# New load order, gelus inside the first up projection, and later transfers in a hybrid encoder block

## The chip, the cores and the metric

The program runs on all 8 cores of one Trainium2 chip, two of the 16 sequences on each core, without talk between cores. The metric is the device time of the slowest core in microseconds. The profile shows one execution on its slowest core, core 0.

## What is computed

One encoder block on x of 16 x 2048 tokens, 1024 wide, in float32:

```
h = rms_norm(x)
lru_x, lru_gate, q, k, v = split(h @ w_in)          # 5 x 512 columns
a = gelu(lru_gate) * rg_lru(causal_conv4(lru_x))    # a scan over tokens
b = rms_norm((softmax1 - lam * softmax2) @ v)       # 4 heads, two maps each, block-causal
x = x + concat(a, b) @ w_out
gate, val = split(rms_norm(x) @ w_up)               # 2 x 3072 columns
x = x + (gelu(causal_conv3(gate)) * val) @ w_down
out = rms_norm(x)
```

## The kernel before, in words

Each core's 4096 tokens are cut into 8 groups of 512, four tiles of 128 tokens each. A group goes through stages, which are functions in the code: N (norm and transposition of x into hT), then the five input projections G (gate, with gelu), L (the LRU with its conv, eight activations per channel block and a scan), Q, K, V; B (attention, per head scores, exponentials, product with V, `finish_head`); C (output projection, residual, second norm); F1 (gate half of the up projection, conv), F2 (gelu of 4 channel blocks at a time, value half of the up projection, product), F3 (down projection, residual, last norm, output). All matmuls take bf16 and accumulate in float32.

Weights come in slabs of 512 x 512: 10 for w_in, 4 for w_out, 24 for w_up, 12 for w_down. `load_slab` (L761) reads a slab the first time as float32 from the weights and casts it to bf16 on the way (1 MB read, 512 KB landed); such casts go out on POOL's queue (L774). The bf16 slab is then written to a copy in device memory, `wslab`, from SP's queue (L780), and every later use reads that copy, again from SP's queue (L787). Sixteen slabs, the second halves of w_up from its third pair and of w_down, are called LATE: they are cast in group 0 and once more in group 1, and written back only in group 1. The input slabs' write-backs are held until the last input slab has landed (`held`, L1289). Slabs live in ringA (4 slots: input and output projections), ringF (5 slots and, in group 0, two more in the unused half of Va), and some first uses in fixed places (aT, Va, xf). Group 0's up and down slabs wait for `b_gate`, a small memset on POOL (L935) that itself waits until the unused half of Va is free. x is loaded into xr, 5 slots, by `load_x` (L658): for groups 0 and 1 from POOL's queue, for the rest from SP's. The group's x is loaded twice, for N and again for the residual in C (L1165). The block called stage, with LRU's small weights, comes at L673, the parameters with the attention bias at L676.

The order of the work is not written out by hand. A list scheduler in the kernel's Python (`Sched.schedule`, L170) gives each engine and each of the two DMA queues its order ahead of time. Every node has readiness, worked out from assumed durations, and a priority. Of the nodes that could start earliest the lowest priority number goes first. `behind` and `soft` make a node come after another in that order; they emit no wait. The waits on the chip come from the buffers alone (`_deps`). Two groups overlap: while group g is in its F stages, attention and LRU of group g+1 are put in the gaps. The priorities are set by `paced` from the tables PAR (input projections), FR (steady groups) and FR0 (group 0), L1270 to 1272; QP (L666) gives the order of the first loads.

ACT holds one table of functions at a time, exponentials and logarithms or gelu. The scheduler counts 1.4 us for a change, and 6 us while work of the current visit (a set of gelus that belong together) is left:

```
tt = t + (6.0 if left.get(cur_visit, 0) else 1.4)
```

The functions that the change touches:

## Time and profile before

| | |
|---|---|
| time, median of 3 runs | 1797.96 us (1789.45 to 1798.74) |
| the profiled execution: time, span | 1788.6 us, 1786.4 us |
| PE busy, share of the span | 1687.2 us, 94% |
| DVE, ACT, POOL busy | 1193.3, 1029.6, 394.6 us |
| spans of the 8 cores | 1772.0 to 1786.4 us |

Busy time of PE holds pipelined matmuls, also those at half clock, so 94% is not 94% of what PE could do. The granted clock is the share of full speed; full speed is 2.4 GHz, and the only other level is 1.2 GHz, so a mean of 0.56 is a mixture of both. The DMA share is the mean busy share of the 16 DMA engines of the core, by the packets' times; where packets overlap it is a little above 1.

### The profile page before, as it was taken

To read this page: it belongs to the slowest core of one execution; us is meant where nothing else is said; L and a number is where in the kernel's file an instruction comes from. 1 tells how busy PE (TensorE), PEld (TensorE's weight loads), DVE (VectorE), ACT (ScalarE), POOL (GpSimd) and SP (SyncE) were. 2 spreads that over 40 slices of the span, in tenths; PEclk is the share of its full clock that TensorE was granted. 3 is DMA by queue.
4 is the path that set the end of the run, shared out by engine and by line. 5 is a ranking of instruction groups with operands and counts; after the bars stand their busy time and mean duration, and the time that the engine had idled before them with its cause. 6 is when DMAs were issued, how large, how long until landed. Compare 5 with 4: busy or idle time off the path is not lost.

```text
span 1786.4 us, 35258 instructions; the slowest of 8 cores (1772.0 to 1786.4 us)
## 1 busy us (share of the span) xinstructions
PE 1687.2 (94%) x11456; PEld 853.4 (48%) x11456; DVE 1193.3 (67%) x2024; ACT 1029.6 (58%) x1393; POOL 394.6 (22%) x660
## 2 busy tenths in 40 slices
PE   6958989989889999999999999999999999999997
PEld 3424444445434555544444445445554555544443
DVE  3579964477662785828975497736967288665834
ACT  4577761367632687725853578536875468932711
POOL 3143622022120221202411152102311013220300
PEclk9968999999999999999999999999999999999999
DMA  9999869647887634437745555536545345543743
GB/s 197 233 227 220 163 154 196 199 130 167 214 210 190 235 132 150 168 116 244 236 157 182 166 174 204 177 131 202 179 164 190 118 151 169 179 156 128 259 142 130
DMA packets 112643, 318.70 MB, mean 178 GB/s; under 512 B 9680, under 2 KB 43728, under 8 KB 112464
## 3 DMA queue, kind: packets, MB, share of 16 engines
q1 hardware_dynamic: 75312, 273.33, 45.8%
q0 software_dynamic: 37152, 43.13, 16.0%
q8 instruction: 95, 1.56, 0.4%
q14 instruction: 84, 0.69, 0.1%
HBM read 291.25 MB, written 59.77 MB: 197 GB/s over the span
## 4 chain that ended last, share of the span: by engine, by line
PE 73%; DMA 14%; DVE 4%; issue 4%; ACT 2%; POOL 1%; DVEq 0%; SPq 0%; POOLq 0%; ACTq 0%
PE pb L854 39%; PE pb L872 23%; PE pb L1096 6%; DMA ringF<-w_up 4%; PE pb L1054 3%; DMA ringA<-wslab 2%; DMA ringF<-w_down 2%; DMA xr<-x 1%; DMA prm<-params 1%; PE pb L821 1%; DMA ringF<-wslab 1%; DMA ringA<-w_in 1%; DVE aT L961 1%; DMA wslab<-Va 1%; DVE facc L961 1%
## 5 line engine op out<-in xcount | busy, mean ns | idle before, releaser
L854 PE MATMUL pb<-hT,ringF 128*128 128x512 bf16 x2896 | 672.2, 380 | 15.4 <-DMA ringF<-w_up 6.2
L854 PEld LDWEIGHTS pb<-hT,ringF 128*128 128x128 bf16 x2896 | 272.1, 98 | 328.1 <-issue 29.7
L872 PE MATMUL pb<-ringF,aT 128*128 128x512 bf16 x1472 | 339.3, 381 | 7.5 <-DMA ringF<-w_down 4.7
L1083 ACT ACTIVATE PT<-pb,prm 128x1024 bf16<-128x1024 f32 (+1 forms) x288 | 294.9, 1061 | 81.3 <-DVE pb L1076 41.3
L840 POOL TENSOR_TENSOR sm<-sm 128x1 f32<-128x1 f32 (+1 forms) x120 | 93.6, 783 | 635.1 <-DVE sm L837 613.9
L1231 DVE TENSOR_TENSOR xf<-pb,xf 128x512 f32<-128x512 f32 x192 | 132.1, 689 | 149.4 <-PE pb L872 148.1
L872 PEld LDWEIGHTS pb<-ringF,aT 128*128 128x128 bf16 x1472 | 141.3, 98 | 175.4 <-issue 16.2
L854 PE MATMUL pb<-hT,ringA 128*128 128x512 bf16 x832 | 197.3, 380 | 6.4 <-DMA ringA<-wslab 3.7
L1216 DVE TENSOR_TENSOR aT<-pb,aT 128x512 bf16<-128x512 f32 x192 | 130.5, 686 | 84.1 <-PE pb L854 80.0
L1096 PE MATMUL pb<-Va,PT 128*128 128x129 bf16 x2176 | 176.1, 223 | 4.6 <-DVE acp L889 2.4
L1096 PEld LDWEIGHTS pb<-Va,PT 128*128 128x128 bf16 x2176 | 145.6, 99 | 71.8 <-issue 23.0
L961 DVE SCALAR_TENSOR_TENSOR facc<-raw,prm,facc 128x512 f32<-128x512 f32 x192 | 143.6, 753 | 24.5 <-ACT facc L955 14.3
L961 DVE SCALAR_TENSOR_TENSOR aT<-raw,prm,facc 128x512 bf16<-128x512 f32 x192 | 145.4, 765 | 4.2 <-DVE facc L956 0.2
L1076 DVE TENSOR_TENSOR pb<-pb,prm 128x512 f32<-128x512 f32 (+1 forms) x152 | 89.2, 596 | 73.9 <-PE pb L1054 73.1
L955 ACT ACTIVATE facc<-raw,prm 128x512 f32<-128x512 f32 x145 | 117.8, 813 | 23.4 <-DVE raw L944 4.7
L854 PEld LDWEIGHTS pb<-hT,ringA 128*128 128x128 bf16 x832 | 78.5, 98 | 97.2 <-issue 11.1
L944 ACT ACTIVATE raw<-pb 128x512 f32<-128x512 f32 x149 | 88.6, 595 | 55.3 <-PE pb L854 30.1
L1241 ACT ACTIVATE hb<-xf 128x1024 bf16<-128x1024 f32 x26 | 27.4, 1055 | 146.8 <-DVE xf L1231 139.7
L800 ACT ACTIVATE hb<-xr 128x1024 bf16<-128x1024 f32 x48 | 50.6, 1055 | 102.1 <-DMA xr<-x 51.4
L872 PE MATMUL pb<-ringA,mixT 128*128 128x512 bf16 x448 | 106.0, 379 | 3.5 <-DMA ringA<-wslab 3.1
L1054 PE MATMUL pb<-qT,KT 64*128 64x128 bf16 x2176 | 87.1, 219 | 14.3 <-ACT PT L1083 14.2
L1207 ACT ACTIVATE aT<-aT 128x2048 bf16<-128x2048 bf16 x48 | 89.8, 1910 | 0.1
(137 smaller groups left out, 1874.4 us busy)
## 6 DMA issues: line engine op xcount, KB each, us to landing
ringF<-wslab SPq DMA_DIRECT2D x236, 512.0 KB, 4.6
ringA<-wslab SPq DMA_DIRECT2D x88, 512.0 KB, 5.0
xr<-x SPq DMA_DIRECT2D x50, 512.0 KB, 6.8
x<-xr SPq DMA_DIRECT2D x32, 512.0 KB, 4.4
xf<-x SPq DMA_DIRECT2D x32, 512.0 KB, 11.7
out<-xf SPq DMA_DIRECT2D x32, 512.0 KB, 4.5
wslab<-ringF SPq DMA_DIRECT2D x28, 512.0 KB, 6.4
ringF<-w_up POOLq DMA_DIRECT2D x23, 512.0 KB, 10.1
```

The lines of the kernel that those rows point to most:

```text
L840: op("pool", 1.0, lambda e: e.tensor_tensor(out=smv(rsn, 0, n), in0=smv(ssn, 0, n), in1=smv("mhalf").to_broadcast([128, n]), op=ALU.pow), ...
L854: last = e.matmul(bank(p), lhsT=w[:, kk, cc * 128:(cc + 1) * 128], rhs=src[:, hf * 4 + kk, :], start=(hf == 0 and kk == 0), stop=(hf == 1 ...
L872: last = e.matmul(bank(p), lhsT=src[:, k0 + hf * 4 + kk, t * 128:(t + 1) * 128], rhs=w[:, kk, :], start=(hf == 0 and kk == 0), stop=(hf == ...
L955: return e.activation(out=o, in_=i, func=AF.Identity, scale=w_ap[:, n:n + 1], bias=b_ap)
L961: nd = op("dve", dve_us(512, ptr=1), lambda e, k=k, last=last: e.scalar_tensor_tensor(out=out if last else tile[:, v.s, :], in0=raw[:, r_. ...
L1054: last = e.matmul(psum[:, s.s + c, k * 128:(k + 1) * 128], lhsT=KT[c * 64:(c + 1) * 64, j // NT, h, (j % NT) * 128:(j % NT + 1) * 128], rh ...
L1076: op("dve", dve_us(2 * wn), lambda e, s=s, lo=k * 128, wn=wn, bias_ap=bias_ap: e.tensor_tensor(out=psum[:, s.s:s.s + 2, lo:lo + wn], in0=p ...
L1083: last_exp = op("act", act_us(2 * wid, ptr=1), lambda e, s=s, pt=pt, wid=wid, h=h: e.activation(out=PT[:, pt.s, :, 0:wid], in_=psum[:, s.s ...
L1096: last = e.matmul(psum[:, acc.s, c * 130:c * 130 + 129], lhsT=PT[:, pt.s, c, k * 128:(k + 1) * 128], rhs=Va[:, j, h, 0:129], start=(j == 0 ...
L1207: op("act", act_us(2048, "sb"), lambda e, k=k: e.activation(out=aT[:, 4 * k:4 * k + 4, :], in_=aT[:, 4 * k:4 * k + 4, :], func=AF.Gelu_app ...
L1216: op("dve", dve_us(512), lambda e, p=p, fc=fc: e.tensor_tensor(out=aT[:, fc, :], in0=bank(p), in1=aT[:, fc, :], op=ALU.mult), reads=[p], w ...
L1231: return e.tensor_tensor(out=xs, in0=bank(p), in1=xs, op=ALU.add)
```

## The change

The first loads are put in another order: gate, LRU, Q, V, K, with the stage block and x of group 1 ahead of the Q slabs and the bias parameters last. The projections follow the same order. In group 0 the gelus of F2 move into F1, each after the conv of its channel blocks and some blocks on, under a visit of their own, and the copy of a later block out of PSUM is put behind the last such gelu. Write-backs of LATE slabs get a tag, `wb2`, for which the scheduler adds 6 us to the readiness. Group 1's first up slabs from the copy, and the x loads of group 1's output projection, are put behind group 0's last down slab. The tables of priorities are replaced.

```
--- before.py
+++ after.py
@@ -23,6 +23,7 @@
 
 SEM = 0.10
 WIN = 3.4133
+LAG = {"wb2": 6.0}
 PART = {"sp": 0.62, "pool": 0.38}
 RATE = {"ldw": 262e3, "ldx": 308e3, "prm": 290e3, "stg": 220e3}
 TAIL = {"pe": 0.17, "act": 0.13, "dve": 0.10, "pool": 0.12}
@@ -89,7 +90,7 @@
 
 class Node:
     __slots__ = ("i", "alts", "fn", "reads", "writes", "preds", "succs", "npred", "pri", "tab", "vts", "dma",
-                 "fin", "eng", "ready", "tag", "opens", "visit", "stg", "soft", "npv")
+                 "fin", "eng", "ready", "tag", "opens", "visit", "stg", "soft", "npv", "lag")
 
 
 class Sched:
@@ -130,6 +131,7 @@
         n.tag = tag
         n.visit = visit
         n.stg = ""
+        n.lag = LAG.get(tag, 0.0)
         n.soft = set()
         n.preds.update(m.i for m in behind)
         for b in n.reads:
@@ -226,7 +228,7 @@
                 fe = free[e]
                 cb = None
                 for n in av:
-                    t = n.ready + slack.get(e, 0.0)
+                    t = n.ready + slack.get(e, 0.0) + n.lag
                     if t < fe:
                         t = fe
                     if n.dma and e == "pool" and len(gone8) >= 8 and gone8[-8] > t:
@@ -663,7 +665,7 @@
 
         node({"sp": 0.1}, lambda e: e.dma_start(out=prm[:, 0:nsmall], in_=par_d[:, 0:nsmall]), writes=[b_prm],
              dma=nsmall * 512, tag="prm", pri=-9)
-        FIRST = ["x00", "s00", "x01", "s01", "x02", "x03", "s10", "s11", "s20", "s21", "prm", "x10", "x11", "x12", "x13", "s30", "s31", "stg", "s40", "s41"]
+        FIRST = ["x00", "s00", "x01", "s01", "x02", "x03", "s10", "s11", "stg", "x10", "x11", "x12", "x13", "s20", "s21", "s30", "s31", "s40", "s41", "prm"]
         QP = {k: -20 + 0.1 * i for i, k in enumerate(FIRST)}
         x0 = [load_x(x_d, 0, t, xr, P_xr, pri=QP["x0%d" % t] if t else -30) for t in range(NT)]
         stg_v = lambda: xf[:, stg_vt.s:stg_vt.s + 2, :].rearrange("p a b -> p (a b)")
@@ -778,14 +780,15 @@
                 if uses[key] == (2 if late else 1):
                     def wb(more=(), pri=pri):
                         node({"sp": 0.1}, lambda e: e.dma_start(out=wsl_d[si], in_=ap()), reads=bufs + ([b_early] if early else []) + list(more),
-                             writes=[b_slabd[si]], dma=524288, pri=pri, tag="wb")
+                             writes=[b_slabd[si]], dma=524288, pri=pri, tag="wb2" if late else "wb")
                     if now[0] < 0:
                         held.append(wb)
                     else:
                         wb()
             else:
                 n = node({"sp": 0.1}, lambda e: e.dma_start(out=ap(), in_=wsl_d[si]), reads=[b_slabd[si]] + ([b_gate] if early else []),
-                         writes=bufs, dma=524288, pri=pri, tag="ld", soft=fifo)
+                         writes=bufs, dma=524288, pri=pri, tag="ld", soft=fifo,
+                         behind=[last_dn[0]] if now[0] == 1 and key[0] == "up" and key[1] < 3 else [])
             chain[line] = (n,)
             return Slab(bufs + ([b_early] if early else []), n, lambda: ap().rearrange("p (kk c) -> p kk c", kk=4))
 
@@ -934,7 +937,7 @@
         def stage_gate(gi):
             op("pool", 0.3, lambda e: e.memset(smv("gate"), 0.0), writes=[b_gate] + b_V[8:16])
 
-        def conv_in(p, n, halo, b_halo):
+        def conv_in(p, n, halo, b_halo, behind=()):
 
             r_ = VT(P_raw)
             node(HALO, lambda e: e.tensor_copy(out=raw[:, r_.s, 3 - n:3], in_=halo), reads=[b_halo], writes=[r_], tag="halo",
@@ -943,7 +946,7 @@
                 o = raw[:, r_.s, 3:3 + G]
                 return e.activation(out=o, in_=bank(p), func=AF.Copy) if e is nc.scalar else e.tensor_copy(out=o, in_=bank(p))
 
-            node({"act": act_us(512), "dve": dve_us(512)}, f, reads=[p], writes=[r_], tag="raw")
+            node({"act": act_us(512), "dve": dve_us(512)}, f, reads=[p], writes=[r_], tag="raw", behind=behind)
             node(HALO, lambda e: e.tensor_copy(out=halo, in_=raw[:, r_.s, 3 + G - n:3 + G]), reads=[r_], writes=[b_halo],
                tag="halo")
             return r_
@@ -1162,7 +1165,7 @@
             home = (P_xf, lambda i: xfb[:, i, :]) if gi == 0 else (P_A, ringA_)
             sl = [[load_slab(("out", c2, hf), *home, pr) for hf in range(2)] for c2 in range(2)]
             for t in range(NT):
-                v = load_x(x_d, gi, t, xr, P_xr, behind=behind)
+                v = load_x(x_d, gi, t, xr, P_xr, behind=list(behind) + ([last_dn[0]] if gi == 1 else []))
                 for c2 in range(2):
                     p = mm_tm(sl[c2], t, mixT, b_mix, soft=[v.ld])
 
@@ -1185,29 +1188,35 @@
             if first:
                 op("pool", 0.6, lambda e: e.memset(fhalo[:], 0.0), writes=b_fhalo)
             cur = None
-            units, convs = [], []
+            units, convs, glu = [], [], []
             for fc in range(24):
                 if fc % 4 == 0:
                     home = (P_xf, xfb_) if gi == 0 and fc // 4 in XF1 else (P_F, ringF_)
                     cur = [load_slab(("up", fc // 4, hf), *home, pr) for hf in range(2)]
                 p = mm_fm(cur, fc % 4, hT2, b_hT2, after=[b_aT[fc]])
                 units.append(p.pe)
-                r_ = conv_in(p, 2, fhalo[:, fc, :], b_fhalo[fc])
+                r_ = conv_in(p, 2, fhalo[:, fc, :], b_fhalo[fc], glu[-1:])
                 a_ = VT(P_fa)
                 n = conv(r_, 2, facc, a_, fw[:, fc, :], pv("fcb", fc, fc + 1), aT[:, fc, :], b_aT[fc])
                 convs.append(n)
+                if gi == 0 and (fc % 4 == 2 or fc == 23) and fc > 4:
+                    glu.append(gelu((fc - 3) // 4, "f0"))
+                if gi == 0 and fc == 23 and len(glu) < 6:
+                    glu.append(gelu(5, "f0"))
             return units, convs
+
+        def gelu(k, visit, **kw):
+            return op("act", act_us(2048, "sb"), lambda e: e.activation(
+                out=aT[:, 4 * k:4 * k + 4, :], in_=aT[:, 4 * k:4 * k + 4, :], func=AF.Gelu_apprx_tanh),
+                      writes=b_aT[4 * k:4 * k + 4], tab="G", tag="gelu", visit=visit, **kw)
 
         def stage_F2(gi, convs, visit):
             pr = S_.pri
             if gi == 0:
                 node({"sp": 0.1}, lambda e: e.dma_start(out=prm[:, ngfb:npar], in_=par_d[:, ngfb:npar]), writes=[b_gfb],
                      dma=(npar - ngfb) * 512, tag="prm", behind=[convs[4]])
-            for k in range(6):
-                op("act", act_us(2048, "sb"), lambda e, k=k: e.activation(
-                    out=aT[:, 4 * k:4 * k + 4, :], in_=aT[:, 4 * k:4 * k + 4, :], func=AF.Gelu_apprx_tanh),
-                   reads=[], writes=b_aT[4 * k:4 * k + 4], tab="G", tag="gelu", behind=[convs[19]] if gi + 1 < ngrp else [],
-                   visit=visit)
+            for k in range(6 if gi else 0):
+                gelu(k, visit, behind=[convs[19]] if gi + 1 < ngrp else [])
             for fc in range(24):
                 if fc % 4 == 0:
                     home = (P_xf, xfb_) if gi == 0 and fc // 4 in XF2 else (P_F, ringF_)
@@ -1217,12 +1226,15 @@
                                                                              op=ALU.mult),
                    reads=[p], writes=[b_aT[fc]], tag="val")
 
+        last_dn = {}
+
         def stage_F3(gi, gates):
             pr = S_.pri
             vx = [load_x(x1_d, gi, t, xf, P_xf, reads=[b_x1[gi][t]], soft=gates[-1:]) for t in range(NT)]
             for c2 in range(2):
                 for ks in range(3):
                     sl = [load_slab(("dn", c2 * 3 + ks, hf), P_F, ringF_, pr) for hf in range(2)]
+                    last_dn[gi] = sl[1].ld
                     for t in range(NT):
                         p = mm_tm(sl, t, aT, b_aT[ks * 8:ks * 8 + 8], k0=ks * 8, tag="dn", soft=[vx[t].ld])
 
@@ -1266,10 +1278,10 @@
                 cum += n.alts.get("pe", 0.0)
             return out
 
-        ORDER = (4, 3, 2, 1, 0)
-        PAR = dict(WB=-3.900, V1=-7.000, Q1=-5.000, K1=-6.000, G1=-4.000, L1=-0.990, B0=-5.700, B0l=3.629, C0=-4.500, L0=-4.000, LL=1.200, L1l=1.200)
-        FR = dict(N=(-0.474, -0.469), A=(-0.225, -0.075), F1=(-0.034, 0.330), G=(0.276, 0.351), F2=(0.391, 0.683), F3=(0.690, 1.033), L=(0.428, 0.622), B=(-0.160, 0.466), C=(0.756, 0.947))
-        FR0 = dict(N=(-0.237, -0.208), A=(0.028, 0.292), F1=(0.059, 0.198), F2=(0.622, 0.914), F3=(0.976, 1.124), B=(-0.125, 0.778), C=(1.305, 1.538))
+        ORDER = (1, 0, 2, 4, 3)
+        PAR = dict(WB=-6.663, V1=-0.328, Q1=-0.529, K1=-1.467, G1=-6.378, L1=-0.697, B0=-3.813, B0l=2.000, C0=-2.900, L0=-9.143, LL=1.165, L1l=1.422)
+        FR = dict(N=(-0.474, -0.469), A=(-0.265, -0.071), F1=(-0.029, 0.330), G=(0.222, 0.346), F2=(0.437, 0.729), F3=(0.649, 1.033), L=(0.467, 0.661), B=(-0.160, 0.466), C=(0.756, 0.947))
+        FR0 = dict(N=(-0.437, -0.408), A=(-0.158, 0.106), F1=(0.058, 0.197), F2=(0.622, 0.894), F3=(0.982, 1.130), B=(-0.038, 0.840), C=(1.305, 1.538))
         paced(-9, 0, 0.9, stage_N, 0)
         paced(-9, 0.9, 1, stage_N, 1)
         for k, c in enumerate(ORDER):
```

## Rows read from the trace of the kernel before

**Rows 1.** Busy time, clock, DMA share by stretch; (x) counts instructions.

```profile
0.00:28.00 28.00, 12.88 (x62) 5.89 (x63) 6.98 (x13) 13.01 (x25) 10.33 (x23) 1.00 0.96 174
28.00:103.00 75.00, 71.13 (x454) 34.88 (x451) 41.69 (x76) 44.27 (x77) 14.97 (x24) 1.00 1.09 236
103.00:148.00 45.00, 21.72 (x173) 13.40 (x174) 39.36 (x67) 31.85 (x51) 23.82 (x29) 0.56 1.06 215
148.00:168.00 20.00, 18.56 (x134) 9.44 (x132) 18.17 (x33) 12.51 (x19) 8.20 (x11) 0.97 0.95 232
168.00:228.00 60.00, 56.78 (x341) 27.00 (x342) 57.58 (x96) 49.45 (x79) 31.50 (x52) 1.00 0.90 172
228.00:240.00 12.00, 7.29 (x24) 2.62 (x23) 10.13 (x19) 11.99 (x7) 2.56 (x2) 0.76 0.40 130
240.00:300.00 60.00, 59.91 (x456) 31.64 (x455) 33.48 (x58) 21.34 (x26) 13.32 (x18) 0.99 0.95 185
300.00:328.00 28.00, 26.52 (x123) 11.82 (x121) 9.69 (x14) 0.00 (x0) 2.23 (x3) 1.00 1.06 221
...
372.00:560.00 188.00, 170.78 (x1125) 86.13 (x1123) 124.12 (x212) 105.03 (x136) 41.88 (x75) 0.95 0.78 193
560.00:1700.00 1140.00, 1122.92 (x7852) 572.99 (x7850) 787.07 (x1337) 705.99 (x938) 235.93 (x412) 1.00 0.51 173
```

**Rows 2.** Waits of PE, 100 to 160 us: total, times, longest.

```profile
PE pb L1054 <- ACT PT L1083: 12.7, 3, 7.4
```

**Rows 3.** PE in order of time: start, length, line, operation, idle before.

```profile
38.96 0.62 PE L1054 MATMUL pb<-qT,KT 64*128 64x128 bf16 x16
...
147.74 10.29 PE L872 MATMUL pb<-xf,mixT 128*128 128x512 bf16 x44
...
182.43 12.43 PE L854 MATMUL pb<-hT,ringF 128*128 128x512 bf16 x56
...
235.40 4.85 PE L854 MATMUL pb<-hT,xf 128*128 128x512 bf16 x11 [4.71 <-DVE aT L1216]
```

**Rows 4.** ACT in order of time.

```profile
92.24 0.69 ACT L996 ACTIVATE thr<-pb,sm 128x512 f32<-128x512 f32 x1
...
227.84 1.28 ACT L1207 ACT_TABLE_LOAD   x1
229.14 10.91 ACT L1207 ACTIVATE aT<-aT 128x2048 bf16<-128x2048 bf16 x6
240.07 1.28 ACT L1083 ACT_TABLE_LOAD   x1
```

**Rows 5.** DVE in order of time.

```profile
143.77 1.25 DVE L1020 TENSOR_TENSOR_SCAN la<-thr,thi 128x512 f32<-128x512 f32 x1 [0.17 <-DVE thi L1016]
```

**Rows 6.** POOL in order of time, its DMA issues among it.

```profile
79.08 0.10 POOL L935 MEMSET sm<- 128x1 f32 x1 [15.77 <-DMA wslab<-Va]
...
131.35 0.58 POOL L660 DMA_DIRECT2D xr<-x  x1 [2.37 <-ACT thi L996]
...
251.94 2.23 POOL L660 DMA_DIRECT2D xr<-x  x4
```

**Rows 7.** DMA issues, 79 to 168 us: count, size, median us to landing.

```profile
xr<-x POOLq DMA_DIRECT2D x3, 512.0 KB, 33.9
```

**Rows 8.** The chain of waits, start and length.

```profile
309.05 19.12 DMA ringF<-w_down
...
328.31 3.61 PE pb L872 x16
```

**Rows 9.** SP's DMA issues in order of time.

```profile
58.46 1.11 SPq L780 DMA_DIRECT2D wslab<-aT  x2
```

**Rows 10.** Page, part 3: packets, MB, share of 16 engines.

```profile
q1 hardware_dynamic: 75312, 273.33, 45.8%
```

**Rows 11.** Waits of SP's queue, 372 to 560 us.

```profile
SPq L420 <- DMA ringF<-w_up: 69.3, 10, 9.8
```

**Rows 12.** DMA issues, 372 to 560 us.

```profile
wslab<-ringF SPq DMA_DIRECT2D x16, 512.0 KB, 3.8
```


## What I expect of the change

> **What bounds the kernel now.** I read the table of stages first: PE busy, granted clock and DMA share of each stretch [rows 1]. From 560 to 1700 us PE is busy for 1122.92 of 1140 us at a granted clock of 1.00, so nothing large can be won there. The losses lie ahead of it. From 103 to 148 us PE is busy for 21.72 of 45 us, and the granted clock is 0.56: most of that stretch is granted 1.2 GHz, after PE had stood waiting. From 228 to 240 it is busy for 7.29 of 12, and from 372 to 560 for 170.78 of 188. The DMA column says something else about the same time: the share is 1.06 to 1.09 from 28 to 148 us, 0.90 from 168 to 228 and 0.40 from 228 to 240. The start is a race between loading every weight once and having work ready for what has landed.
>
> What PE wants at 103 to 148 is in the waits: 12.7 us for exponentials of the attention, the longest 7.4 [rows 2]. The order of events shows why there is nothing else to do. Attention of group 0 has its first score matmul at 38.96 us, because V, K and Q come first; the output projection of group 0 starts only at 147.74, and the first long run of up projection matmuls at 182.43 [rows 3]. The output projection needs the LRU half too, whose first sigmoid runs at 92.24 [rows 4] and whose last scan runs at 143.77 [rows 5]. It also needs x again: three of these loads go out on POOL's queue, the last at 131.35 [rows 6], and land after 33.9 us at the median, so at about 165 [rows 7]. So LRU coming last, and x behind it, make the hole.
>
> The chain of waits then ends the stage of group 0 on a transfer: the last w_down slab is on its way from 309.05 to 328.2, and PE goes on at 328.31 [rows 8]. Group 0 is finished when the last weight has landed and been used.
>
> **Part by part: the order of the input slabs and x early.** Gate and LRU slabs first, the stage block (LRU's gate weights) right after, x of group 1 before the Q, V and K slabs. No transfer is added; ten casts, seven x loads, stage and the bias parameters change places on POOL's queue. The parameters, now last, are wanted by the first bias addition only, after the first scores. LRU of group 0 took 143.77 + 1.25 - 92.24 = 52.8 us from its first sigmoid; if that begins near 45 us, it ends near 98. Attention can't begin before the K slabs, now last: the write-backs, which wait for the last input slab, go out from 58.46 [rows 9], so first scores at about 62, some 23 us later than 38.96. I expect the output projection at 110 to 120 and the up projection near 150, each about 30 us earlier. The price: the gate needs all four x tiles where V took them one by one, so V's 32 matmuls in the first 28 us move behind: 32 x 0.222 = 7.1 us of PE (12.43 us for 56 matmuls [rows 3]). DVE has room to take LRU earlier, 41.69 of 75 us busy from 28 to 103 [rows 1].
>
> Two bounds hold for what the earlier start is worth at the end of group 0. By PE: the idle time from 103 to 328 is 23.28 + 1.44 + 3.22 + 4.71 + 0.09 + 1.48 = 34.2 us, and the work done at half clock another 12.5 (clock 0.56 means 0.88 of the stretch at 1.2 GHz, so 21.72 x 0.88 / 2 = 9.6; the 0.97, 0.76 and 0.99 stretches give 0.6, 1.7 and 0.6). 46.7 less the 7.1 is 40, rounded: no more can be won here. By DMA: share times length, summed to 328 us, is 26.9 + 81.8 + 47.7 + 19.0 + 54.0 + 4.8 + 57.0 + 29.7 = 320.9 us; at the 1.09 of 28 to 103 throughout it would be done at 294, 34 us earlier. Not all comes back, since ring slots are freed by PE and DVE: I take half, **-17**, with 0 and -34 as ends.
>
> **Loads delayed.** The four x loads of group 1's output projection, issued at 251.94 on POOL among the w_up casts [rows 6], move behind the last w_down load, and so do the first reloads of group 1's up slabs from the bf16 copies, four of which can go out ahead of that slab's landing. That is eight transfers of 512 KB. The SP queue moved 273.33 MB in 45.8% of 1786.4 us [rows 10], so 1.57 us each, 12.5 in all, over 1.09: **-11.5** for the last w_down slab. Behind the moved issues on SP stand group 1's later loads; what is late next is x for group 1's output projection, which has the Q, K and V projections of group 2 ahead of it as cover (96 matmuls, 21 us at the rate of [rows 3]). If that cover is gone, one landing of some 7 us is open: bounds -11.5 and -4.5.
>
> **Gelus inside the up projection.** Six gelus are moved, none is added. Today they stand in one block: table load at 227.84, gelus from 229.14 for 10.91 us, table load at 240.07 [rows 4], and PE waits 4.71 us for the first gated product [rows 3]. That wait is part of the 34.2 us above, so I don't count it again. What is added are table loads: the row shows 1.28 us each, two per separate visit. The code holds exponentials back by 6 us while gelus of the visit are left, so I take two visits more, 5.1 us of ACT, at nothing on the path: ACT is busy for 49.45 + 11.99 = 61.4 of 72 us from 168 to 240, so 10.6 are free. With five visits more it is 12.8, and the cover is gone. The rule against this part is in the Trainium skill, ScalarE: Activation LUTs, section "Table sets: the hidden batching unit": finish all calls of one set before switching. Its section "What ACT_TABLE_LOAD costs" adds a drain of 1.38 us to the 1.28 us load; the trace agrees with the load, and shows no drain at this switch, since the gelu begins 1.30 us after the load began. By the price of that Trainium skill page five more visits would be 26.6 us rather than 12.8.
>
> **Late write-backs.** Each of 16 slabs that are cast twice gets its write-back placed 6 us later in the order. No wait is emitted; only SP's queue order changes. From 372 to 560 SP waits 69.3 us in 10 waits on casts, up to 9.8 [rows 11], with reloads queued behind. PE's idle time there is 17.2 us. Ends: -17 if all of it was this, and +43 (the fifth rival). I take **-3**, nearest to nothing, since most of these waits have other reloads already in the ring. The new priorities elsewhere I take at 0, between -17 (all idle time of 560 to 1700) and the same lost again.
>
> **The sum.** -17 - 11.5 - 3 = -31.5, rounded -31. The profiled execution took 1788.6 us (span 1786.4), so it would take 1757.6. The median of the runs is 1797.96, 9.4 above it, with one run at 1789.45; I put the -31 against the median: 1767. Of this kernel a measurement can tell about 0.5% (9 us) from no change.
>
> **Rivals.** (1) *DVE and ACT take over*, 0.15. From 103 to 240 DVE is busy for 39.36 + 18.17 + 57.58 + 10.13 = 125.2 of 137 us. If LRU's work doesn't get ahead of 103, all that can close is 11.8 us: 1786. The gelus' table loads point the same way: ACT would be full as well. For: 96% in the stretch of the up projection. Against: 33 us of DVE unused before 103. By the Trainium skill's batching rule (ScalarE: Activation LUTs, "Table sets: the hidden batching unit") ACT would fill up in this way.
>
> (2) *The hole is refilled by a wait for w_up*, 0.13, so that the change does not do what its order says. The up projection's casts of group 0 wait for a gate that POOL passes at 79.08, after 15.77 us on a write-back of a Va slab [rows 6]; the write-backs still wait for the last input slab, so the gate may not move, and the casts land when they did. Then only the delayed loads count, less the 7.1 us of V's matmuls: -4, so 1794, no difference that can be told.
>
> (3) *All of it comes back*, 0.14: -40 by PE's bound, and -10 of the 17.2 us in group 1, so 1748.
>
> (4) *Attention's chain is late*, slower, 0.07. Group 0's attention took from 38.96 to the output projection at 147.74, 109 us. If that is its own length and not waiting for LRU, starting 23 us later puts the output projection at 171, and with the -3 the time is 1818. It decides if the last head ends after 148 us. Against it: DVE was idle for 33 us in the first part of it.
>
> (5) *Late write-backs hold ring slots*, slower, 0.05. A write-back lands after 3.8 us [rows 12]. A slab pair feeds PE for 32 matmuls, 7.1 us; 6 + 3.8 is 2.7 more, and over 16 slabs 43 us. With the -28.5 of the start that gives 1812, if every one of them reaches PE. It decides from the point where group 1's casts wait for write-backs rather than for PE, and it passes the gain when two thirds of them do.
>
> **How the numbers follow.** The forecast keeps 0.46, its own range 1755 to 1780. Faster by over 0.5% (below 1789) are the forecast, (3) and nearly all of (1): 0.73. Within 0.5%: (2) and the rest of (1): 0.15. Slower: (4), (5): 0.12. The range leaves out the slower cases and a little below (3): 1740 to 1800.
>
> **What would show it.** The stretch 103 to 148 should have PE above 0.8 busy and a clock near 1.00; LRU's first sigmoid near 45 us; the output projection's first matmul at 110 to 120; the last w_down slab landed near 300; no block of six gelus, and four to eight more table loads at most. Wrong would be: first w_up matmul not before 170; PE waiting over 15 us in total for w_up casts between 100 and 200; or over 20 us of idle time between 372 and 560.

## The result, and the profile after

The changed kernel takes 1784.38 us (median of 9 runs), the kernel before 1795.64 (9 runs of the same series). The ratio is 0.9939, interval 0.9923 to 0.9955: 11 us faster, where 31 were forecast. Medians here and below are over all runs; ratios leave out the runs in which the cores of a die showed a lower clock, so they are the numbers to compare. The profiled execution took 1784.38 us, its span is 1782.8. Lines of the code move by 2 or 3 (L854 is now L857, L872 L875, L1171 L1174).

The table of stages of the changed kernel, core 0 (columns as in [rows 1]):

```profile
28.00:103.00 75.00, 73.74 (x437) 34.90 (x445) 52.40 (x94) 59.94 (x105) 24.22 (x34) 1.00 1.08 242
103.00:148.00 45.00, 32.76 (x238) 19.06 (x241) 39.84 (x70) 33.58 (x54) 21.36 (x25) 0.77 1.03 207
148.00:168.00 20.00, 16.39 (x114) 9.25 (x114) 12.05 (x20) 7.16 (x10) 4.75 (x7) 0.90 1.08 228
168.00:228.00 60.00, 55.79 (x294) 26.62 (x299) 55.83 (x95) 41.85 (x52) 30.74 (x52) 0.92 0.94 177
228.00:240.00 12.00, 11.84 (x99) 6.53 (x99) 6.37 (x13) 9.15 (x10) 1.54 (x2) 1.00 0.74 200
...
372.00:560.00 188.00, 170.79 (x1099) 85.51 (x1119) 115.45 (x200) 106.53 (x138) 47.62 (x72) 0.96 0.76 191
```

The hole of 103 to 148 us is half closed: PE 32.76 us busy instead of 21.72 [rows 1], the clock 0.77 instead of 0.56. The wait in front of the value half, 4.71 us [rows 3], is gone from 228 to 240.

PE of the changed kernel in order of time, the events of [rows 3]:

```profile
26.27 7.54 PE L857 MATMUL pb<-hT,ringA 128*128 128x512 bf16 x23 [1.48 <-DVE raw L943]
...
70.01 0.62 PE L1057 MATMUL pb<-qT,KT 64*128 64x128 bf16 x16
...
142.18 0.38 PE L1147 MATMUL pb<-ident,ob 128*128 128x128 bf16 x4 [1.66 <-DVE ob L1139]
...
143.87 10.90 PE L875 MATMUL pb<-xf,mixT 128*128 128x512 bf16 x43 [0.48 <-DMA xr<-x]
...
174.37 15.66 PE L857 MATMUL pb<-hT,ringF 128*128 128x512 bf16 x62 [0.99 <-DVE hT L828]
```

Attention of group 0 starts 31 us later than before (70.01, not 38.96) and its last head is transposed at 142.18. So the output projection starts only 3.9 us earlier, the long run of up projection matmuls 8.1 (over the 8 cores, the first up projection matmul comes at 170.4 us at the median instead of 179.8). The end of attention hardly moved at all; the same transposition of the last head in the kernel before:

```profile
141.10 0.38 PE L1144 MATMUL pb<-ident,ob 128*128 128x128 bf16 x4 [1.63 <-DVE sm L837]
```

LRU did what was expected; the first sigmoid and, on DVE, group 0's last scan:

```profile
37.78 0.66 ACT L999 ACTIVATE thr<-pb,sm 128x512 f32<-128x512 f32 x1
```

```profile
95.62 1.21 DVE L1023 TENSOR_TENSOR_SCAN la<-thr,thi 128x512 f32<-128x512 f32 x1
```

What the up projection then waits for stands in the chain of waits of the changed kernel, 95 to 185 us (start, length, what):

```profile
124.84 37.84 DMA xr<-x
163.68 0.56 POOL sm L843
164.57 0.69 DVE xr L1174
...
172.62 1.24 DVE hT L828
173.86 0.51 issue
174.37 4.98 PE pb L857 x15
```

In this stretch the chain is one load for 37.84 us: the last x tile of group 0's output projection. In the kernel before, the chain from 125 to 175 us goes through DVE, ACT, POOL and PE, with no transfer in it (ahead of that it waits for a w_up cast, from 82.14 to 124.69). POOL shows why the load goes out at 124.84:

```profile
101.76 0.10 POOL L938 MEMSET sm<- 128x1 f32 x1 [2.06 <-PE pb L857]
...
119.15 0.74 POOL L776 DMA_DIRECT2D ringF<-w_up  x1 [4.69 <-DMA ringF<-w_up]
120.69 0.82 POOL L989 CAST xcb<-xc 128x512 bf16<-128x512 f32 x1 [0.79 <-DVE xc L964]
121.48 1.57 POOL L843 TENSOR_TENSOR sm<-sm 128x1 f32<-128x1 f32 x2
123.86 1.02 POOL L843 TENSOR_TENSOR sm<-sm 128x4 f32<-128x4 f32 x1 [0.81 <-DVE sm L840]
124.84 0.60 POOL L662 DMA_DIRECT2D xr<-x  x1
```

A cast waits 4.69 us for an earlier cast to land, and behind it stand the reciprocal roots (L843) of group 2's input norm. Until these are done, group 2's last x tile keeps its slot of xr, which the load needs. The 4.69 us are not a wait for a ring slot, and not all waits come from the buffers, as the part on the kernel before says: `_emit_node` gives POOL's transfers eight semaphores in turn (`dpool`, L109), so each issue also waits for the landing of the one eight before it. The cast at 119.15 is the tenth issue since 103.01, and the second cast's write-back starts at 118.7. No run changed that number of semaphores.

In the later groups PE waits longer for casts of slabs: from 372 to 560 us 10.7 us at the median of the cores, 6.7 before. Core 5, PE's waits from 372 to 560 us, in the kernel before and the changed one:

```profile
PE pb L872 <- DMA ringF<-w_down: 5.3, 2, 2.8
PE pb L854 <- DMA ringF<-w_up: 3.2, 1, 3.2
```

```profile
PE pb L857 <- DMA ringF<-w_up: 6.6, 2, 6.0
PE pb L875 <- DMA ringF<-w_down: 6.6, 2, 4.8
```

From here on "x1 of group 1" is the time at which the last store of group 1's x1 goes out (the end of its output projection), median of the 8 cores of the profiled execution: 373.5 us before, 355.2 after. So 18.3 us were there by then, of which the slowest core's time keeps 11.

### The profile page after: what moved, and what is told of

The parts are those of the page before. It is cut to its first block, busy times and chain, and to the rows that moved or that the text cites. A ratio compares the mean times of both kernels' runs of the same rounds, so it can differ in the third digit from the quotient of the medians.

```text
span 1782.8 us, 34962 instructions; the slowest of 8 cores (1756.3 to 1782.8 us)
## 1 busy us (share of the span) xinstructions
PE 1669.4 (94%) x11244; PEld 854.5 (48%) x11456; DVE 1193.2 (67%) x2022; ACT 1013.2 (57%) x1374; POOL 408.3 (23%) x681
## 4 chain that ended last, share of the span: by engine, by line
PE 70%; DMA 9%; issue 7%; DVE 7%; ACT 4%; POOL 2%; DVEq 0%; ACTq 0%; POOLq 0%; SPq 0%
PE pb L857 36%; PE pb L875 23%; PE pb L1099 5%; DMA xr<-x 4%; PE pb L1057 3%; DMA ringA<-wslab 3%; DVE aT L964 1%; DMA ringF<-w_down 1%; PE pb L824 1%; DMA ringF<-w_up 1%; ACT raw L947 1%; DVE facc L964 1%; ACT PT L1086 1%; POOL raw L943 1%; ACT facc L958 1%
## 5 line engine op out<-in xcount | busy, mean ns | idle before, releaser
L857 PE MATMUL pb<-hT,ringF 128*128 128x512 bf16 x2800 | 665.2, 381 | 23.5 <-DMA ringF<-w_up 6.7
L857 PEld LDWEIGHTS pb<-hT,ringF 128*128 128x128 bf16 x2896 | 273.3, 98 | 332.4 <-issue 32.5
L875 PE MATMUL pb<-ringF,aT 128*128 128x512 bf16 x1432 | 340.2, 381 | 10.6 <-DMA ringF<-w_down 7.7
L843 POOL TENSOR_TENSOR sm<-sm 128x1 f32<-128x1 f32 (+1 forms) x120 | 93.8, 784 | 623.8 <-DVE sm L840 617.0
L875 PEld LDWEIGHTS pb<-ringF,aT 128*128 128x128 bf16 x1472 | 141.7, 98 | 174.4 <-issue 16.3
L857 PE MATMUL pb<-hT,ringA 128*128 128x512 bf16 x801 | 195.8, 387 | 7.3 <-DMA ringA<-wslab 2.6
L1099 PEld LDWEIGHTS pb<-Va,PT 128*128 128x128 bf16 x2176 | 146.8, 99 | 67.8 <-issue 16.7
L964 DVE SCALAR_TENSOR_TENSOR facc<-raw,prm,facc 128x512 f32<-128x512 f32 x192 | 143.2, 753 | 21.9 <-ACT facc L958 13.4
L803 ACT ACTIVATE hb<-xr 128x1024 bf16<-128x1024 f32 x53 | 55.9, 1054 | 139.7 <-DVE xr L1174 59.8
L857 PEld LDWEIGHTS pb<-hT,ringA 128*128 128x128 bf16 x832 | 79.8, 99 | 99.9 <-issue 14.5
L958 ACT ACTIVATE facc<-raw,prm 128x512 f32<-128x512 f32 x138 | 112.3, 814 | 21.6 <-DVE raw L947 5.5
L875 PE MATMUL pb<-ringA,mixT 128*128 128x512 bf16 x432 | 104.9, 379 | 9.2 <-DMA ringA<-wslab 7.8
L950 POOL COPY fhalo<-raw 128x2 f32<-128x2 f32 x140 | 64.2, 459 | 171.4 <-ACT raw L947 100.4
L1174 DVE TENSOR_TENSOR xr<-pb,xr 128x512 f32<-128x512 f32 x64 | 44.1, 690 | 85.8 <-PE pb L875 73.3
```

Source lines behind the costliest of these rows:

```text
L843: op("pool", 1.0, lambda e: e.tensor_tensor(out=smv(rsn, 0, n), in0=smv(ssn, 0, n), in1=smv("mhalf").to_broadcast([128, n]), op=ALU.pow), ...
L857: last = e.matmul(bank(p), lhsT=w[:, kk, cc * 128:(cc + 1) * 128], rhs=src[:, hf * 4 + kk, :], start=(hf == 0 and kk == 0), stop=(hf == 1 ...
L875: last = e.matmul(bank(p), lhsT=src[:, k0 + hf * 4 + kk, t * 128:(t + 1) * 128], rhs=w[:, kk, :], start=(hf == 0 and kk == 0), stop=(hf == ...
L950: node(HALO, lambda e: e.tensor_copy(out=halo, in_=raw[:, r_.s, 3 + G - n:3 + G]), reads=[r_], writes=[b_halo], tag="halo")
L958: return e.activation(out=o, in_=i, func=AF.Identity, scale=w_ap[:, n:n + 1], bias=b_ap)
L964: nd = op("dve", dve_us(512, ptr=1), lambda e, k=k, last=last: e.scalar_tensor_tensor(out=out if last else tile[:, v.s, :], in0=raw[:, r_. ...
```

## The experiments

The kernel before ran beside each of these on the same chip (its medians are 1786.16 to 1795.35 us), so ratios are what compares across experiments. The changed kernel's ratio is 0.9939.

**1. The new order, without it and alone.** Old `ORDER`, `FIRST`, `PAR`, `FR`, `FR0` in the changed kernel; and these five, new, in the kernel before.

```
a_old_order: ORDER = (4, 3, 2, 1, 0) ...   b_new_order: ORDER = (1, 0, 2, 4, 3) ...
```

> The kernel after with the old order of the input slabs, the old list of first loads and the old tables of priorities; the gelus in the up projection, the delayed write-backs and the delayed loads stay. Theory 1 (the gain comes from the new order, by way of an earlier end of group 0's output projection): the output projection of group 0 starts at 147 us again and the ratio to before is 0.998 to 1.001. Theory 2 (the delayed transfers and the moved gelus carry the gain, as the -11.5 of the prediction says): the ratio stays near 0.994.

> The kernel before with the new order of the input slabs, the new list of first loads and the new tables alone; gelus in F2, no delay of write-backs or loads. Theory 1: 0.993 to 0.996, nearly all of the gain. Theory 2: 0.998 or more.

Measured: 1798.59 us, ratio 1.0034 (1.0017 to 1.0051), and 1792.83, 0.9993 (0.9977 to 1.0009). Neither half is faster alone; x1 of group 1 is at 373.9 and 365.8.

**2. The gelus back in F2; the lag off.**

```
-                if gi == 0 and (fc % 4 == 2 or fc == 23) and fc > 4:
+                if False:
...
-            for k in range(6 if gi else 0):
+            for k in range(6):
```

> The kernel after with group 0's six gelus back in F2, in one block behind conv 19. If the gelus inside the up projection close the gap that stood before the first gated product (4.7 us idle, and 1.7 us of work at half clock after it), the gap returns and the ratio goes up by 0.003 to 0.004, to about 0.997. If their table loads cost what the gap cost, there are fewer table loads and the ratio stays at 0.994.

```
-LAG = {"wb2": 6.0}
+LAG = {"wb2": 0.0}
```

> The kernel after with the 6 us of the write-backs of twice-cast slabs set to 0. If the delay frees SP's queue for reloads (the -3 of the prediction), the ratio goes up by 0.001 to 0.002. If late write-backs hold ring slots (the fifth rival), group 1 gets shorter without it and the ratio falls to 0.990 or less. If neither, no difference beyond the interval.

Measured: 1790.69, 0.9985 (0.9969 to 1.0000), and 1784.59, 0.9951 (0.9930 to 0.9971). Moving the gelus is worth 0.46%, 8 us, with x1 of group 1 at 363.8 without it. PE's idle time from 168 to 240 us, median of the cores, is 8.2 us with the gelus in one block and 2.3 in the changed kernel. The lag is worth nothing that can be told.

**3. Is the hole full of other groups' work?** The matmuls of group 1's LRU, or the x loads of group 2's input norm, put behind group 0's output projection.

```
+        for n in l1n:
+            if n.tag == "mm": n.preds.add(c0n.i)      # a_l1_late: c0n is C(0)'s last residual addition
...
-  load_x(x_d, gi, t, xr, P_xr, after= ...
+  load_x(x_d, gi, t, xr, P_xr, behind=[c0x_[0]] if gi == 2 else [], after= ...      # a_n2_late
```

> The kernel after with the LRU projections of group 1 put behind group 0's last residual addition in the scheduler's order, so that no LRU work of group 1 shares DVE, ACT and POOL with group 0's attention (in the kernel after three of its four channel blocks run from 97 to 142 us). Theory A (group 0's attention is last, and is slowed by a full DVE and ACT): the output projection of group 0 starts 10 to 20 us before 143.9. Theory B (the x loads for its residual are what it waits for): it stays at 142 to 145. The time: if the start gain is kept, ratio to before 0.988; if the LRU work only moves into the up projection, where DVE is as full, 0.994 to 0.998.

> The kernel after with the x loads of group 2's first norm put behind the x loads of group 0's output projection. Theory B: the residual's x lands by 100 us rather than at 143, and the output projection of group 0 starts 10 to 20 us earlier. Theory A: only the norm's own share of ACT and DVE leaves the attention (4 tiles, 1.06 + 1.15 us of ACT and 1.22 of DVE each, 14 us over two engines), so it starts at most 7 us earlier; the ratio stays within 0.003 of 0.994.

Measured: 1792.32, 0.9980 (0.9968 to 0.9992), and 1812.04, 1.0093 (1.0071 to 1.0116). With LRU of group 1 away the last head of group 0 comes at 135.2 us instead of 142.1, the last x load goes out at 110.5 instead of 124.7, and the up projection starts at 161.2 instead of 170.4 (medians of the cores). But the work comes back in the up projection (10.5 us of idle time from 168 to 228, median of the cores, against 2.3). With group 2's x late, ACT meets it in its own order, with the attention behind it:

```profile
144.17 1.06 ACT L803 ACTIVATE hb<-xr 128x1024 bf16<-128x1024 f32 x1 [5.96 <-DMA xr<-x]
```

**4. Does the start wait for w_up?** Gate slabs in Va and Q slabs in aT, so that the gate on POOL opens before group 1's Q projection.

```
-  ("in", 1, 0): Fixed(b_aT[8:12], aT...), ("in", 2, 0): Fixed(b_V[8:12], slabF[NRF]) ...
+  ("in", 2, 0): Fixed(b_aT[8:12], aT...), ("in", 1, 0): Fixed(b_V[8:12], slabF[NRF]) ...
```

> The kernel after with the gate slabs in the unused half of Va and the Q slabs in aT, the reverse of the kernel after. Va is then free once both groups' gates are done, and POOL passes the gate for the w_up casts some 25 us before 101.8. The prediction's second rival (the hole is refilled by a wait for w_up): PE is freed earlier and the ratio falls to 0.985 or less. If w_up is not what PE waits for, as the lack of any such wait from 100 to 300 us says, the ratio stays within 0.003 of 0.994.

Measured: 1800.82, 1.0027 (1.0009 to 1.0045). The casts go out from 67.98 us, not 103, and the output projection starts at 158.40, later. An x load waits on POOL for a cast: it is the eleventh issue since 67.98, and the third, a cast on its way from 69.51 to 119.32, has to land first. The root stands behind it, DVE behind that, then PE. The chain of waits and the three engines of this kernel:

```profile
69.51 49.81 DMA ringF<-w_up
```

```profile
119.90 0.54 POOL L662 DMA_DIRECT2D xr<-x  x1 [7.62 <-DMA ringF<-w_up]
120.46 1.05 POOL L843 TENSOR_TENSOR sm<-sm 128x4 f32<-128x4 f32 x1
```

```profile
121.61 0.70 DVE L1139 TENSOR_TENSOR ob<-acp,sm 128x512 bf16<-128x512 f32 x1 [6.22 <-POOL sm L843]
```

```profile
122.57 0.59 PE L1147 MATMUL pb<-ident,ob 128*128 128x128 bf16 x4 [8.07 <-DVE ob L1139]
```

**5. The new priorities of groups 1 to 7.** The old FR table in the changed kernel, then single entries of it, and the new one in the kernel before.

```
 new: A=(-0.265, -0.071) G=(0.222, 0.346) F2=(0.437, 0.729) F3=(0.649, 1.033) L=(0.467, 0.661)
 old: A=(-0.225, -0.075) G=(0.276, 0.351) F2=(0.391, 0.683) F3=(0.690, 1.033) L=(0.428, 0.622)
 a_old_fr all old; a_old_f23 F2, F3; a_old_a A; a_old_gl G, L; b_new_fr: before, all new
```

> The kernel after with the old table of priorities of the steady groups (FR) alone; group 0's table and all else stay. Between the third output projection and the end the kernel after takes 966.8 us at the median of the cores, the kernel before 962.1. If the new table costs that, the ratio falls by 0.002 to 0.003, to about 0.991, and that stretch is back at 962. If it is the later start into the same order that costs it, no difference.

> The changed kernel with two entries of its FR table set back: F2 (gated product) and F3 (down projection), whose windows overlap by 0.08 in the new table and don't in the old one; A, F1, G and L stay new. If the overlap is what costs the 11.7 us that the whole old table gives back, about 1774, and group 3 to the end (x1 stored of group 3 to the last output) takes 961 us rather than 967 at the median. Rival: the shift of the attention and of the gate (A from -0.225 to -0.265, G, L) is what costs, so 1784 as in the changed kernel. Halfway, 1779, would leave both at work.

> The kernel before with the new FR table and nothing else. If the new table costs by itself, about the 11.7 us that setting it back gave on the changed kernel: 1807. If it costs only together with the new order of the input slabs or the gelus in the up projection, 1795 within 5 us. If it was made for the old order, faster: 1788.

> The changed kernel with one entry of its FR table set back: A (Q, K, V and gate projections of the group after next, from -0.265 to -0.225). If the earlier start of these projections is what costs in groups 1 to 7, close to the 1772.7 of the whole old table, with group 3's x1 to the last output at 961 us at the median of the cores. If G and L are what costs, 1784.

> The changed kernel with two entries of its FR table set back: G (gate product of the next group, 0.222 to 0.276) and L (LRU of the next group, 0.467 to 0.428), so that the LRU of the next group begins earlier, under the gated product. If that is what costs, close to 1772.7; if the A entry is, 1784. If neither this nor A alone comes below 1779, the cost is not in one entry but in how they lie to each other.

Measured: all old 1772.69, 0.9884 (0.9865 to 0.9903), clear of both kernels. F2 and F3 alone 1789.00, 0.9968 (0.9954 to 0.9981), no gain. A alone 1780.34, 0.9926 (0.9898 to 0.9953), not told from the changed kernel. G and L alone 1774.52, 0.9884 (0.9846 to 0.9922): these two are the cost. New in the kernel before 1804.02, 1.0056 (1.0034 to 1.0077), so the table costs some 10 us on either order. It shows in the slowest cores, most of all: the three of the changed kernel with the longest spans, and the same of the kernel with old G and L (span, clock):

```profile
core 0: 1782.8 us, clock 0.982
...
core 5: 1777.1 us, clock 0.987
core 6: 1775.4 us, clock 0.985
```

```profile
core 0: 1767.8 us, clock 0.990
...
core 5: 1769.3 us, clock 0.989
core 6: 1768.2 us, clock 0.989
```

PE's waits of core 5 with old G and L, 372 to 560 us:

```profile
PE pb L857 <- DMA ringF<-w_up: 4.5, 3, 2.2
...
PE pb L875 <- DMA ringF<-w_down: 2.2, 2, 2.0
```

That is 6.7 us where the changed kernel has 13.2, and it holds for the other cores: at the median of the eight, 6.4 us instead of 10.7. From 328 to 1720 us this core's PE waits 26.5 us for transfers in the changed kernel, and 16.7 here. Why a later LRU makes the casts of group 1 late wasn't tried.

**6. The order with the old table, and the terms of the delayed transfers.** The kernel before with new `ORDER`, `FIRST`, `PAR`, `FR0` alone; then a_old_fr without the two holds (the `behind` terms that delay transfers), and with the lag off (edit as in 2).

```
-                         behind=[last_dn[0]] if now[0] == 1 and key[0] == "up" and key[1] < 3 else [])
+                         behind=[])
...
-                v = load_x(x_d, gi, t, xr, P_xr, behind=list(behind) + ([last_dn[0]] if gi == 1 else []))
+                v = load_x(x_d, gi, t, xr, P_xr, behind=list(behind))
```

> The kernel before with the new order of the input slabs, its x loads, its priorities of the start (ORDER, FIRST, PAR, FR0) and nothing else: the FR table of groups 1 to 7 stays old, the gelus stay in one block, no lag, no holds. Theory: the costs add up. The same kernel with the new FR table took 0.9993 of the time before, and that table costs 0.56% alone on the kernel before: 0.9937, so 1784 against 1795. The prediction's term for this part alone was -17 us: 1778. Rival, the order brings something only together with the gelus in the up projection: 0.998 to 1.000, 1792 or more.

> The changed kernel with the old FR table, and with both holds taken out: the four x loads of group 1's output projection and the first reloads of group 1's up slabs no longer wait for the last w_down load. The prediction's term of -11.5 us says these eight transfers then stand ahead of the last w_down slab again and cost 11.5 us: 1784 against 1772.7, the x1 stored of group 1 at about 369 us. My theory now says that group 0 ends at PE's pace and never waits for a w_down cast, so the holds hide behind nothing: 1772.7 within 4 us, and the x1 stored of group 1 at 358 within 3 us, with PE's waits for w_down from 220 to 330 us below 3 us. A rival on the other side: without the holds x is there earlier for group 1 and it gains some 5 us: 1768.

> The changed kernel with the old FR table, and with the 6 us lag of late write-backs set to 0. The prediction's term says 3 us slower: 1776. On the changed kernel itself the lag made no difference that could be told (1784.59 against 1784.38), so theory: 1772.7 within 4 us. Rival, the lag orders the SP queue so that reloads of group 1 come sooner, and the new FR table had covered that up: 1780 or more, with PE's idle time from 372 to 560 us back from 11.7 to 14 or more (median of the cores).

Measured: 1786.38, 0.9957 (0.9931 to 0.9984), so the order is worth 8 us (3 to 12 by the interval), not 17. Without the holds 1781.38, 0.9918 (0.9894 to 0.9942): some 6 us slower than a_old_fr, with intervals that just overlap. So a gain of the holds in the whole time is likely but not shown; x1 of group 1, where the term was to show, is at 357.3 against 357.9. With the lag off 1777.74, 0.9908 (0.9877 to 0.9939), not told from a_old_fr; PE's idle time from 372 to 560 is 10.5 against 11.7 us, no return to 14.

**7. Does the last x load hold the up projection?** In a_old_fr, group 0's x loads for the output projection go by SP (`d_x_sp`); group 2's roots go to ACT (`d_rstd_act`); both (`d_both`).

```
-  {"pool": 1.0} if src_d is x_d and gi < 2 and (gi, t) != (0, 0) ...
+  {"pool": 1.0} if src_d is x_d and gi < 2 and (gi, t) != (0, 0) and (gi or "pri" in kw) ...
...
-            if rsn[:4] == "rsn1" and now[0] < 2:
+            if rsn[:4] == "rsn1" and now[0] < 3:
```

> The changed kernel with the old FR table, and with the three x loads of group 0's output projection that POOL issues among the w_up casts (the last at 124.9 us, landing 36 to 38 us later) issued by SP instead; every engine's other work keeps its place but for a few rows. The chain of waits of the changed kernel runs from 124.8 to 162.7 us on this last load and on to the up projection at 174.4. If that landing is what the start now hangs on, the last residual addition of group 0 comes at 145 to 160 instead of 162.8, the up projection before 168, and the x1 stored of group 1 some 4 to 8 us earlier than 358: 1766 to 1769. If the DVE and ACT work of the same stretch sets the up projection anyway, the load lands early and nothing moves: 1772.7 within 4. On the other side: SP's queue holds the load behind a write-back that waits for a w_up cast, so it lands no earlier and the copies behind it are late too: 1778.

> The changed kernel with the old FR table, and with the reciprocal root of group 2's input norm done on ACT (logarithm and exponential of one value a row, as groups 0 and 1 have it) instead of POOL, where it stands behind a cast that waits 4.7 us for its ring slot. The last x load of group 0's output projection waits for the slot of group 2's last x tile, which is read 10 us after its sum of squares because of that. If POOL's queue is what delays it, the load goes out at about 115 rather than 124.9, lands near 150, and the gain is 4 to 8 us: 1766 to 1769. If not: 1772.7 within 4. On the other side, two small operations more for each tile on ACT, which is busy for 33.6 of 45 us from 103 to 148: slower by some 2 us, 1775.

> Both edits of the two runs beside this one: x of group 0's output projection by SP, and group 2's reciprocal root on ACT. If the landing of the last x tile is what the start hangs on, the slot is free near 112, the load lands by about 135, before the output projection starts, and what is left is the output projection itself (its 64 matmuls from 143.9, about 14 us) and the norm behind it: up projection at 163 to 166 and 1763 to 1767. If DVE and ACT set it, 1772.7 within 4.

Measured: d_x_sp 1763.20, 0.9877 (0.9849 to 0.9904); d_rstd_act 1777.93, 0.9947 (0.9931 to 0.9964); d_both 1771.68, 0.9919 (0.9892 to 0.9946). The loads of x from 85 to 180 us, KB each and median us to landing, in the changed kernel and in d_x_sp:

```profile
xr<-x POOLq DMA_DIRECT2D x3, 512.0 KB, 35.5
```

```profile
xr<-x SPq DMA_DIRECT2D x4, 512.0 KB, 10.4
```

In d_x_sp the last of these loads goes out at 123.45, hardly earlier than the 124.84 of the changed kernel, but no transfer is left in the chain of 95 to 185 us. The up projection starts at 166.5 at the median of the cores, against 172.0 in a_old_fr and 170.4 in the changed kernel. PE of d_x_sp, core 7:

```profile
166.78 10.97 PE L857 MATMUL pb<-hT,ringF 128*128 128x512 bf16 x48 [0.61 <-DVE hT L828]
```

Its x1 of group 1 is at 350.9, 7.0 earlier than in a_old_fr, inside the 4 to 8 expected. In the whole time the two can't be told apart. In d_rstd_act the load goes out at 118.31 and the chain holds no transfer, but the last head comes at 144.0 instead of 142.1 and the up projection at 172.5 (medians of the cores; a_old_fr 172.0). So the load is one of two limits close together; the end of attention is the other. Both runs with the roots on ACT missed what was expected: they are slower than the same kernel without that edit, 0.9947 against 0.9884 and 0.9919 against 0.9877. Where that time goes is open.

## Why the prediction was wrong

The direction was right, and 1784 lies in the range. The size failed, in all five terms, and that it came out in the range is partly luck: two terms that were put at nothing, -8 and +10, nearly cancel.

| term | forecast | runs |
|---|---|---|
| order of the slabs, x early | -17 | -8 (0.9957) |
| eight delayed transfers | -11.5 | nothing by 357 us; to the end some -6, not shown (0.9918 against 0.9884) |
| late write-backs | -3 | nothing that can be told |
| gelus inside the up projection | 0 | -8 (0.9939 against 0.9985) |
| new priorities elsewhere | 0 | +10 (0.9939 against 0.9884; 1.0056 alone) |

The runs' column adds up to -12 with the -6 and to -6 without it, where -11 were measured; each of its numbers is uncertain by some 3 us or more.

**"I expect the output projection at 110 to 120 and the up projection near 150"** is the step that failed first. LRU's part of it held (37.78 and 95.62 us, forecast 45 and 98), and so did the 7.1 us of V: idle time up to 28 us went from 15.1 to 22.2. What the sum put at nothing were the two other things that the output projection wants. One is attention, which only rival (4) had: its last head came at 141.10 before, some 4 us ahead of LRU's end, so as long as it ends there, an earlier LRU brings those 4 us and not 30. After the change, first scores come at 70.01, not 62, and the last head 72 us later, beside group 1's LRU and group 2's norm. The other is x. I had named "x behind it" as part of the hole, and then sized the part without it: its last load moves only from 131.35 [rows 6] to 124.84, and experiment 7 shows that its landing holds the up projection. The prediction's own sign of being wrong, first w_up matmul not before 170, came true on core 0 (174.37).

**"At 1.09 throughout it would be done at 294"** measured a race that did not set the end. Even before the change PE was idle for 0.09 + 1.48 us from 240 to 328 [rows 1], though the chain went through the last w_down slab. From 220 to 300 us PE waits for no transfer at all in the changed kernel, and group 0 ends when PE is through. That is why the delayed transfers, sized at what DMA would save, bring nothing visible by the end of group 1's output projection. What came back is in PE: its idle time from 28 to 328 us fell from 38.8 to 20.9 us (sums of the medians over cores by stretch), less the 7 added before 28. Of what is left, 11.8 us are in the hole.

**Gelus "at nothing on the path".** I took added table loads as the cost and the 4.71 us wait as already counted. No load is added: there are 18 on core 0 before and after. The gelus stay one visit, spread out. ACT of the changed kernel:

```profile
190.37 1.28 ACT L1209 ACT_TABLE_LOAD   x1
191.67 1.91 ACT L1209 ACTIVATE aT<-aT 128x2048 bf16<-128x2048 bf16 x1
...
228.24 1.91 ACT L1209 ACTIVATE aT<-aT 128x2048 bf16<-128x2048 bf16 x1 [2.96 <-DVE aT L964]
230.17 1.28 ACT L1086 ACT_TABLE_LOAD   x1
```

The price is paid by attention's exponentials instead, none between 177.2 (174.94 + 2.26) and 231.47 us; PE has up projection matmuls for that time. By the batching rule of the Trainium skill (ScalarE: Activation LUTs, "Table sets: the hidden batching unit") a split would cost a switch each; no run here shows a split, since the scheduler kept one switch on each side. With the old order, gelus, holds and lag together are slower than before (1.0034); the gelus alone weren't tried there.

**New priorities "at 0, between -17 and the same lost again".** The bound held, the value didn't: +10, from G and L. **Late write-backs:** SP's waits for w_up casts fell as meant, 69.3 us [rows 11] to 19.8, and are 59.7 with the lag off (`a_lag0`), but the time doesn't follow: 0.9951 against 0.9939.

**The rivals.** (1), DVE and ACT take over, gave 1786 and comes nearest in time, though not by its condition, since LRU of group 0 was done by 97. DVE is full (19.30 of 20 us from 80 to 100, 19.03 from 120 to 140), but d_x_sp starts the up projection 5.5 us earlier than a_old_fr, and DVE is as busy there as in the changed kernel (39.51 and 39.84 of 45 us from 103 to 148). In part it holds: with group 1's LRU out of the way attention does end 7 us earlier, and the work is paid for later (experiment 3). (2), a wait for w_up: the gate moved from 79.08 to 101.76 since group 1's Q projection now reads Va until then, and yet PE waits for no w_up cast before 372 us; experiment 4, with the casts out 35 us earlier, is slower. (3), all comes back, would need a closed hole. (4) asked for the last head after 148; it came at 142.18. Before, it came at 141.10, 102 us after the first scores, so most of the 109 was attention and not waiting for LRU; but the 102 was not its own length either, since 72 were enough after the change. (5), late write-backs hold slots: experiment 6 shows no such cost.

## What to carry to other kernels

When a stage gets a late input early, list everything else that the stage reads and put a time to each; the second latest decides what the move is worth. A saved transfer counts only where the end of the stretch waits for one, so look at what ends last after the change, not before it. New scheduling tables that come along with a change are a change of their own: run them alone.

## What was not expected of the hardware

The x tiles of group 0's output projection, 512 KB each without a cast, took 35.5 us at the median to land from POOL's queue, among w_up casts, and 10.4 us (9.0 to 13.4) from SP's in d_x_sp, in the same stretch at a DMA share of 1.03 and 1.04 from 103 to 148 us (medians of the cores). In the changed kernel itself the first of the four tiles goes by SP, and lands after 12.6 us. That the casts ahead of it in its queue make the difference is the likely cause, not shown. The Trainium skill (DMA: Bandwidth & Descriptors, "SWDGE vs HWDGE vs iDMA") gives casts to GpSimd's queue and plain copies to SP's or ACT's; the trace agrees, with the plain copies 25 us sooner from SP's. An engine's order also binds across kinds of work: in experiment 4 a DMA issue on POOL that waited 7.62 us for an earlier transfer to land held a 1 us root behind it, and PE waited 8.07 us for that.
